# Fifteen of the 64 low halves of the input weights computed on GpSimd instead of VectorE, in a two-layer hybrid encoder step

**Profile.** The page is one execution under the profiler, slowest core; times in us unless marked ns, Lnnn a source line. Parts: engine busy times, 40 slices in busy tenths (PEclk is TensorE's granted clock), DMA queues, the critical chain, the costliest instruction groups (busy, mean ns, idle before and its releaser), DMA issues. The chain is left out here.

```text
span 4091.8 us, 56951 instructions
## 1 busy us (share of the span) xinstructions
PE 3597.7 (88%) x17520; PEld 1686.7 (41%) x17620; DVE 2641.7 (65%) x6168; ACT 2335.3 (57%) x4386; POOL 989.3 (24%) x1712
## 2 busy tenths in 40 slices
PE   5999999986888889889859999999768888898897
PEld 3555555542333323343335555555423333233343
DVE  7666666656666766656276666666567767666562
ACT  5333333327679888777253333333277898886772
POOL 0010000015533332334001100000155333323340
PEclk8999999996889999989979999999968899999899
DMA  5111111115200000001151111111152000000001
GB/s 186 39 37 37 40 38 39 37 27 146 76 30 33 21 23 26 15 28 35 38 186 38 37 41 37 37 39 39 28 147 75 33 29 21 22 26 15 29 34 38
DMA packets 168514, 194.54 MB, mean 48 GB/s; under 512 B 76576, under 2 KB 114464, under 8 KB 168288
## 3 DMA queue, kind: packets, MB, share of 16 engines
q1 hardware_dynamic: 168288, 192.01, 15.3%
HBM read 130.57 MB, written 61.36 MB: 47 GB/s over the span
## 5 line engine op out<-in xcount | busy, mean ns | idle before, releaser
L1441 ACT ACTIVATE signs<-sc,mid 128x640 bf16<-128x640 f32 (+14 forms) x720 | 974.7, 1355 | 252.0 <-POOL mid L1497 235.0
L362 PE MATMUL PJ<-w_in_hi,hTh 128*128 128x512 f16 (+2 forms) x2176 | 809.3, 372 | 63.6 <-DVE hTl L845 33.8
L363 PE MATMUL PJ<-w_in_lo,hTh 128*128 128x512 f16 (+2 forms) x2176 | 807.7, 371 | 0.0
L364 PE MATMUL PJ<-w_in_hi,hTl 128*128 128x512 f16 (+2 forms) x2176 | 807.5, 371 | 0.0
L1346 PE MATMUL PV<-pt,va_p 128*65 128x512 f32 x1088 | 582.3, 623 | 81.7 <-ACT pt L1421 71.4
L1589 DVE SCALAR_TENSOR_TENSOR sc<-rl,iwb,sc 128x512 f32<-128x512 f32 (+5 forms) x602 | 415.9, 709 | 289.1 <-ACT rl L1412 280.5
L1494 POOL TENSOR_SCALAR dlt<-cnta,stp 128x1 f32<-128x1 f32 (+1 forms) x720 | 275.6, 383 | 1138.5 <-ACT signs L1441 1136.5
L1497 POOL TENSOR_SCALAR mid<-mid,dlt,stp 128x1 f32<-128x1 f32 (+1 forms) x720 | 436.0, 606 | 75.6
L1526 DVE CUSTOM_DVE_ANT_0 junkb<-AX,mneg 128x512 bf16<-128x512 f32 (+5 forms) x720 | 412.4, 601 | 40.6 <-PE AX L1291 32.4
L1421 ACT ACTIVATE pt<-LG 128x512 f32<-128x512 f32 (+1 forms) x612 | 330.5, 554 | 141.0 <-PE LG L1331 98.7
L1412 ACT ACTIVATE rl<-AX 128x512 f32<-128x512 f32 (+5 forms) x688 | 345.3, 530 | 109.0 <-PE AX L1304 82.6
(11 more groups left out here) (262 smaller groups left out, 5774.8 us busy)
## 6 DMA issues: line engine op xcount, KB each, us to landing
yt<-y_d SPq DMA_DIRECT2D x32, 512.0 KB, 3.5
out<-xr SPq DMA_DIRECT2D x32, 512.0 KB, 2.6
w_in_hi<-in SPq DMA_DIRECT2D x40, 256.0 KB, 5.5
w_stage<-in SPq DMA_DIRECT2D x40, 256.0 KB, 4.0
x<-in SPq DMA_DIRECT2D x16, 512.0 KB, 3.8
w_in_lo<-in SPq DMA_DIRECT2D x32, 256.0 KB, 6.4
y_d<-ga SPq DMA_DIRECT2D x32, 256.0 KB, 2.0
q<-q_d SPq DMA_DIRECT2D x32, 256.0 KB, 2.8
```

The costliest lines, as they stand in the source:

```text
L362: mm(out, hTh[:, par, c, 0:T], weights(g, c, wh), start=(c == 0), stop=False)
L363: mm(out, hTh[:, par, c, 0:T], weights(g, c, wl), start=False, stop=False)
L364: last = mm(out, hTl[:, par, c, 0:T], weights(g, c, wh), start=False, stop=(c == DC - 1))
L1441: A(signs[p][0:T, 0:W], sc[u % 3][0:T, 0:W], ACT.Sign, scale=-1.0, bias=small[u % 3]["mid"][0:T, :], accum_out=small[u % 3]["cnta"][0:T, : ...
```

**Old kernel.**

| | before |
|---|---|
| time, median of 3 | 4093.64 us (4093.3 to 4095.45) |
| the profiled execution, its own time | 4093.64 us |
| its span in the profile | 4091.8 us |
| PE busy | 3597.7 us, 88% |
| DVE busy | 2641.7 us, 65% |
| ACT busy | 2335.3 us, 57% |
| POOL busy | 989.3 us, 24% |
| mean granted clock of PE | 0.937 of full speed |

**Task.**

```python
h = rms_norm(x, norm_g)
proj = jnp.einsum('btd,dn->btn', h, w_in)          # w_in: 1024 x 3,912 columns
(aq, ak, av, ag, iq, ik, iw, bq, bf, bi, bg, cq, ck, cv, cg) = jnp.split(proj, SPLIT_IDX, axis=-1)
...
ya = sparse_attention(...) * jax.nn.silu(ag)       # top 256 keys of an indexer
yb = rms_norm(ob, hgrn_norm_g) * jax.nn.silu(bg)   # gated linear recurrence
yc = rms_norm(oc, ret_norm_g) * jax.nn.silu(cg)    # retention
out = x + jnp.einsum('btm,md->btd', concatenate([ya, yb, yc]), w_out)
```

**Modification.** Two constants that were empty get values. In groups 2 to 6, the chunks 2, 5 and 7 of each group get their low half from POOL instead of DVE: 15 chunks per layer. POOL does it in two instructions, a product with the gain in place in the staging buffer, then the subtraction of the high half. DVE skips these chunks. For all chunks of groups 2 to 6, a load that reuses a staging buffer now waits until all 8 low halves of that chunk's group are there (`DC` is 8), where it waited for the first `c + 1` of them.

```diff
 SPARE = (6, 7)
-POOL_GROUPS, POOL_LOW = range(0), ()
+POOL_GROUPS, POOL_LOW = range(2, 7), (2, 5, 7)
```

**Effect.** Slower: a run takes 0.8% more time than it did.

| | before | after |
|---|---|---|
| time, median | 4093.47 us (6 runs) | 4125.94 us (6 runs, 4124.53 to 4126.95) |
| ratio to before | | 1.008, 95% interval 1.0066 to 1.0093 |
| profiled execution, its own time | 4093.64 us | 4124.83 us |
| span in the profile | 4091.8 us | 4123.0 us |
| POOL busy | 989.3 us | 1070.5 us |

The change made the kernel 32.5 us slower. DVE has 30 instructions fewer and is busy 2.8 us longer.

The account below looks back on a forecast made before the run. During each layer's weight preparation TensorE is not the bound: it waits 13.3 us for low halves. Later loads for the last group add +2.4 to +3 us per layer, +5 to +6 us in all: 4099 us, range 4090 to 4111 us.

Parts of the forecast that it names:

- the sum: Over both layers' weight preparation: +2.4 to +3 us per layer, +5 to +6 us in all.
- VectorE's relief: First block of each layer: 15 of 64 low halves leave VectorE, 15 x 0.747 = 11.2 us per layer.
- GpSimd's pair: GpSimd's two instructions for one low half: 2.0 us or somewhat more per chunk, some 6.5 us for three.
- up to the seventh group (group 6) the costs and VectorE's relief roughly balance: Preparation up to the seventh group: VectorE's shorter queue saves perhaps 1 us, returned through later loads.
- the last group (group 7) pays: Its loads wait for the whole seventh group, to about 73; ScalarE resumes near 76, 2.4 us late.
- the delay reaches the end: VectorE's rotation behind the last loads releases TensorE, so the delay stays; later blocks give nothing back.
- The way to the other side: GpSimd's pair under 1.7 us, relief carries through every group: 4 us per layer, 4085 us; chance of faster 0.13.

**Why the prediction was wrong.**

The forecast was about 4099 us, with no more than +17.5 us in its range; the kernel took 4125.94 us, 32.5 us more.

In each layer's first block, weights come in groups 0 to 7 of eight chunks. SyncE loads a chunk, ScalarE writes its high half, VectorE its low half, and a buffer is loaded again once its low half is there. This preparation ended at 84.4 us of layer 0 before, and at 100.8 after the change.

**The main cause.** GpSimd's instructions slow VectorE's, and VectorE is what the first block runs on. With GpSimd running the same 15 pairs per layer on tiles that nobody reads, and all else as before, the kernel took 4124.09 us against 4094.50, 29.6 us more. In the change itself three costs add up, against a small gain. With the fifteen low halves made by nobody the kernel was 9.2 us faster; GpSimd's pairs beside that, used by nobody, cost 16.7 us (contention), waiting for GpSimd's results 10.9 us more, and loads that wait for whole groups 14.1 us more, in all 32.5 us. The sizes depend on this order: alone, the longer waits cost 15.1 us. TensorE's granted clock between 28 and 110 us also fell, from 0.88 to 0.78; how much of each cost passes through it stays open.

**Missing from the sum: contention.** The sum took VectorE's relief as 11.2 us per layer at 0.747 us for each low half and kept that price for the others; what GpSimd's work does to VectorE was put at nothing. (Three of the fifteen are 328 columns wide and took 0.555 us, so at these prices it is 10.6 us.) Measured, the relief was 1.5 us of VectorE's busy time in layer 0: 50 low halves took 32.9 us before, 35 took 31.4 us after, with means of up to 1252 ns, and 23.9 us with no pairs of GpSimd beside them. VectorE's other work slowed too: two scans went from 0.88 to 2.02 us. The Trainium skill has the rule, in "SBUF — State Buffer", section "Who interferes with whom": VectorE's second read and write port is GpSimd's only one, an instruction of VectorE with two inputs in SBUF contends with one of GpSimd that reads SBUF, so does a `tensor_scalar` in a two-port mode, and the one that comes second is held until the first is done. The traces agree on which instructions meet. The low half reads the staged weight and the high half, both in SBUF, and is slowed. The multiply-add whose second operand is in PSUM kept its 0.41 us beside GpSimd's product, and a reciprocal kept its 1.75 us. They agree on the hold beside the subtraction: a 0.29 us `tensor_scalar` of VectorE that started behind one took 1.27 us and ended 0.14 us after it. Beside the product they don't: GpSimd's record of one runs from 43.69 to 45.69 us, and the low half that VectorE started within it ended at 45.35, so it was slowed but not held to the end.

**Mis-sized: GpSimd's pair.** It was put at 2.0 us or somewhat more, from a subtraction of 1.24 us and a cast of 0.67 us. The subtraction was right, 1.15 to 1.38 us. The product with the gain was not a cast's price: 1.56 us at the least and up to 2.07 us beside VectorE. The pair took about 3.1 us and three pairs 9.0 to 9.7 us, not 6.5, against 5 us in which ScalarE makes a group. With the product left out, GpSimd had one instruction per chunk, and the loss fell from 32.5 to 18.1 us. The Trainium skill, "GPSIMD Engine Reference", section "Elementwise — side-by-side cycle accounting", gives 4497 ns for a float32 `tensor_tensor` add over 2048 elements. A quarter of that, as an estimate, is 1.12 us, and the trace agrees for the subtraction of 512, with 1.15 us and up.

**Wrong: that up to the seventh group (group 6) the costs and VectorE's relief roughly balance.** By then 9.3 us of the 16.4 were lost: ScalarE began group 6 at 74.23 us, not 64.89. Group 4 ended on GpSimd at 63.17 us, and four loads of group 5 waited for it, from 52.11 to 63.20, with ScalarE idle for 7.22 us behind them. With the longer waits alone, and no work on GpSimd, the kernel already took 4109.56 us, 15.1 us more. In that run the same loads went out at 56.73 and the loads of group 7 at 76.24, where they had been 52.11 and 69.20, ScalarE waited 8.96 us for group 7, and the preparation ended 8.0 us late.

**Right in kind, too small: the last group (group 7) pays.** Its loads do wait for the whole group 6, and ScalarE does stand for them: 10.88 us, started at 90.11 instead of 73.92. Of these 16.2 us, 9.3 were inherited, and 6.9 belong to this stage, where 2.4 were forecast.

**Right: the delay reaches the end.** The preparation ended 16.4 us late in layer 0 and 30.1 us late in layer 1, where it took 15.9 us more by itself. TensorE stood 12.3 us behind the last group in layer 0, where it had stood 7.8. The span grew by 31.2 us; between the two preparations 2.2 us came back.

**The way to the other side** (a cheap pair on GpSimd and a relief that carries through, 4 us per layer) was sized well. With the 15 low halves left out altogether the kernel took 4085.37 us, 9.2 us less, 4.6 us per layer. The condition on the pair's price, under 1.7 us, was not met, and this is the relief without its cost for VectorE: with GpSimd's pairs beside it, used by nobody, the kernel took 4102.06 us.

**What to carry to other kernels.**

Before work is moved from VectorE to GpSimd, check the forms of what stays on VectorE. If it reads two tiles of SBUF, count on a slower VectorE while GpSimd works, not only on GpSimd's own price; a run with GpSimd working on idle tiles measures it. A shared counter that coarsens a buffer's release from one chunk to a group is a change of its own: here it cost 15.1 us with no work moved at all. And a late release can grow on its way: in that run the loads of group 5 went out 4.6 us late and the preparation ended 8.0 us late. So count from the first group on.

**What the runs showed of the hardware that was not expected.**

- Halving GpSimd's instructions did not halve VectorE's slowdown: with one subtraction of GpSimd for each of the 15 chunks, 35 low halves in layer 0 took 30.6 us of VectorE, and with the full pair 31.4 us. With no work of GpSimd beside them they took 23.9 us.
- GpSimd's 128x512 float32 product with a per-partition gain took 1.56 us at the shortest, more than its two-input subtraction to float16 (1.15 us), and was slowed in turn, to 2.0 us, beside VectorE.
- A low half that VectorE started while GpSimd's product ran could end before that product did (45.35 against 45.69 us), while a `tensor_scalar` behind a subtraction ended just after it.
- GpSimd's `memset` of 128x512 float16 took 0.52 us.
